# Decode attention of the first layer computed inside its projection, with re-spread cache copies and a rotated page order

## The edit

The key scores of the decode attention are now computed while the projection of layer one runs: its tiles come in the order all queries, all keys, all values; the queries of each sample are spread over the partitions by a product with a one-hot matrix, and VectorE multiplies them with the cached keys as they lie and sums over each head. The softmax and the value products follow between the tiles of the values, and the new token's row has products of its own behind the projection. The cached rows come in 24 loads of 1 MB through three slots. The first scores of both prompt attentions are issued before the last tile of the projection ahead of them, the diagonals of the first prompt attention are made by another VectorE operation, the memory-to-memory copies are spread in another way over SyncE's queue, and GpSimd's compression pages are issued as 12 to 15, then 8 to 11.

```diff
+NA = 3
+NK = 12
...
+                if k == B_AIN:
+                    j = (j // 4 % 3) * 12 + j // 12 * 4 + j % 4
...
-                if i >= 4 and shifts:
-                    d, s = shifts.pop(0)
+                if i < B_AOUT:
+                    n_copies = 1 if i >= 4 and i % 4 else 0
+                elif B_UP0 <= i < B_BIN:
+                    n_copies = 1 if i % 3 == 0 else 0
+                else:
+                    n_copies = {B_UP0 - 1: 16, B_UP1 - 1: 20}.get(i, 1 if i >= B_UP1 else 0)
+                for d, s in shifts[:n_copies]:
                     sp.dma_start(d, s).then_inc(S["copies_done"], 16)
+                del shifts[:n_copies]
...
+            def a_load(i):
+                if i == 1:
+                    ...
+                if NA <= i < NA + NK:
+                    pool.wait_ge(S["qa_read"], 2 * (i - NA) + 2)
+                elif i >= NA + NK:
+                    pool.wait_ge(S["pva_done"], i - NA - NK + 1)
+                src = a_source(i)
+                pool.dma_start(a_slot(i).rearrange("p (b n) -> p b n", b=src.shape[1]), src).then_inc(a_landed[i % NA], 16)
...
             for h in range(H):
+                if h == 2:
+                    for i in range(NA, 2 * NK):
+                        a_load(i)
...
-                cmp_loads(pool, b, range(SP_PAGES, 16), kp_landed)
+                cmp_loads(pool, b, (12, 13, 14, 15, 8, 9, 10, 11), kp_landed)
...
+            def spread_q(n):
+                g, b = n // NB, n % NB
+                pe.wait_ge(S["oneh_ready"], 3)
+                pe.wait_ge(S["rows_evac"], DC * (g + 1))
+                if n >= 2:
+                    pe.wait_ge(S["qa_read"], n - 1)
+                for x in range(2):
+                    mm = pe.matmul(bk[4 + 2 * (n % 2) + x][:, :], oneh[32 * g:32 * g + NB, b, :], rowq[32 * g:32 * g + NB, 512 * x:512 * x + 512],
+                                   start=True, stop=True)
+                mm.then_inc(S["qbc_done"], 1)
+
+            def values_a(q):
+                st, x, g = q // 6, q // 3 % 2, q % 3
+                a_arrived(pe, NK + q)
+                for j in range(NJ):
+                    mm = pe.matmul(bk[4 + 2 * st + x][32 * j:32 * j + H, :], LA[:, NJ * st + j, g, :], a_slot(NK + q)[:, 512 * j:512 * j + 512],
+                                   start=(g == 0), stop=False)
+                mm.then_inc(S["pva_done"], 1)
...
+            for s in range(72):
+                blk, half = s // 2, s % 2
+                if half == 0:
+                    pe.wait_ge(w_landed[blk % NW], 16 * (blk // NW + 1))
+                if s == 71:
+                    pe.wait_ge(S["gemm_evac"], E_AIN + 71)
+                    score_a(0)
+                tile(blk, half, E_AIN + s, hT).then_inc(S["gemm_done"], 1)
+                if held is not None:
+                    pe.wait_ge(S["gemm_evac"], E_AIN + s)
+                    rows(s - 1, *held)
+                kind, g, c = s // 24, s // 8 % 3, s % 8
+                held = ((qT[:, g, c, :], kT[:, g, c, :], vtmp[:, s % 2, :])[kind], kind > 0)
+                if 10 <= s < 10 + NG * NB:
+                    spread_q(s - 10)
+                ...
+                if s >= 61:
+                    pe.wait_ge(S["pa_ready"], 1)
+                    values_a(s - 61)
+            values_a(11)
...
+            for i in range(2 * NS):
+                st, x = i // 2, i % 2
+                for j in range(NJ):
+                    mm = pe.matmul(bk[4 + i][32 * j:32 * j + H, :], LA[0:64 + NB, NJ * st + j, 3, :], rowv[0:64 + NB, 512 * x:512 * x + 512],
+                                   start=False, stop=True)
+            mm.then_inc(S["pnew_done"], 1)
...
-            for n in range(n_sel0):
-                if n + 1 < n_sel0:
-                    turn(n + 1)
-                it, _, (g, x) = groups[n]
-                b, sq = it[1], squares(n)
-                ...
-                for i in range(4):
-                    c = 4 * x + i
-                    mm = pe.matmul(bk[4 + b % 2][:, g * H + 2 * c:g * H + 2 * c + 2], sq[:, i * P:(i + 1) * P], qbd[:, g, b, c, :],
-                                   start=True, stop=True)
-                mm.then_inc(S["sq_used"], 1)
...
-            for b in range(NB):
-                arrived(pe, ("av", b))
-                ...
-                        mm = pe.matmul(bk[6][:, (b * DC + c) * 2:(b * DC + c) * 2 + 2], src[:, g * D + c * P:g * D + (c + 1) * P],
-                                       LA[:, b, g, 2 * c:2 * c + 2], start=(g == 0), stop=(g == NG - 1))
...
+            def dots(n):
+                g, b = n // NB, n % NB
+                dve.wait_ge(S["qbc_done"], n + 1)
+                a_arrived(dve, n // 2)
+                k, scr = a_slot(n // 2)[:, (n % 2) * D:(n % 2 + 1) * D], scrs[n % 2]
+                if n >= 2:
+                    dve.wait_ge(S["qa_read"], n - 1)
+                dve.tensor_tensor(scr[:, 0:512], bk[4 + 2 * (n % 2)][:, :], k[:, 0:512], ALU.mult)
+                link(dve.tensor_tensor(scr[:, 512:D], bk[5 + 2 * (n % 2)][:, :], k[:, 512:D], ALU.mult))
+                dve.tensor_reduce(LA[:, b, g, :], scr.rearrange("p (h d) -> p h d", h=H), AX.X, ALU.add).then_inc(S["qa_read"], 1)
...
-                dve.tensor_scalar(diag_a[:, u % 2, :], ident[:, :], rc2[:, u % 4:u % 4 + 1], None, ALU.mult).then_inc(S["diag_ready"], 1)
+                dve.scalar_tensor_tensor(diag_a[:, u % 2, :], ident[:, :], rc2[:, u % 4:u % 4 + 1], ident[:, :], ALU.mult, ALU.mult).then_inc(S["diag_ready"], 1)
...
+            for s in range(72):
+                kind, g, c = s // 24, s // 8 % 3, s % 8
+                ...
+                dve.tensor_tensor((qT[:, g, c, :], kT[:, g, c, :], vtmp[:, s % 2, :])[kind], src, y_r, ALU.mult).then_inc(S["gemm_evac"], 1)
+                ...
+                if 11 <= s < 11 + NG * NB:
+                    dots(s - 11)
+                if s == 51:
+                    logits_new()
...
+                    if p == 20:
+                        pe.wait_ge(S["gates_ready"], 1)
+                        pe.wait_ge(S["gemm_evac"], E_BIN + 19)
+                        score_b(0)
+                        score_b(1)
...
```

More of the change, by code:

```diff
@@ L137, in program @@
         S = {n: ctx.enter_context(nc.semaphore(n)) for n in SEMS}
+        a_landed = [ctx.enter_context(nc.semaphore(f"a_landed{i}")) for i in range(NA)]
         w_landed = [ctx.enter_context(nc.semaphore(f"w_landed{i}")) for i in range(NW)]
@@ L336, in copy_squares @@
         def copy_squares(copy, n):
[L339 to L341 removed]
+            return copy(turned_b[:, n % NTB, :], bk[2 + n % 2][:, :])
         def freed(eng, i):
[L345 to L346 removed]
+            if i < NC:
                 eng.wait_ge(S["cg_turned"], 2 * NCG * (NB - 1))
[L348 removed]
+                return
+            it = items[i - NC]
+            if it in last_group:
                 eng.wait_ge(S["sq_turned"], last_group[it] + 1)
[L350 to L351 removed]
             else:
@@ L480, in load @@
                 it = items[i]
[L481 to L486, removed]
+                freed(pool, i)
                 dst, sem = cring[:, i % NC, :], c_landed[i % NC]
                 kind, b = it[0], it[1]
[L489 to L493, removed]
+                if kind in ("wk", "wv"):
                     for j in range(NJ):
@@ L531, in _ @@
                 ins.then_inc(S["diag_ready"], 1)
-            for i in range(2 * NB + 2, len(items)):
+            for i in range(2, len(items)):
                 load(i)
@@ L573, in _, with rows @@
             mm.then_inc(S["bias_done"], 1)
-            def rows(r, src):
+            def rows(r, src, prompt=True):
                 b = bk[2 + r % 2]
@@ L579, in rows @@
                     pe.wait_ge(S["rows_evac"], r - 1)
-                for rt in range(RT):
+                for rt in range(RT if prompt else 0):
                     pe.transpose(b[:, rt * P:(rt + 1) * P], src[:, rt * P:(rt + 1) * P], ident[:, :])
@@ L621, in score_a @@
                 mm.then_inc(S["scores_done"], 1)
+            held = None
+            for s in range(72):
[13 more added lines that the diff above has]
+                    spread_q(s - 10)
+                if s == 53:
+                    pe.wait_ge(S["smax_in"], 1)
+                    pe.transpose(bk[7][:, 0:P], mxa, ident[:, :]).then_inc(S["smax_turned"], 1)
+                if s == 55:
+                    pe.wait_ge(S["smax_diag"], 1)
+                    pe.matmul(bk[7][:, P:2 * P], ones[:, :], diag, start=True, stop=True).then_inc(S["smax_bc"], 1)
+                if s == 59:
+                    pe.wait_ge(S["smax_sum"], 1)
+                    pe.matmul(bk[7][:, 2 * P:3 * P], ones[:, :], mxa, start=True, stop=True).then_inc(S["smax_den"], 1)
+                if s >= 61:
+                    pe.wait_ge(S["pa_ready"], 1)
+                    values_a(s - 61)
+            values_a(11)
+            pe.wait_ge(S["gemm_evac"], E_AOUT)
+            rows(71, *held)
             def turn_probs(u, widths, src, diags):
```

(131 more changed lines are left out.)

354 lines of the change are left out of this document (134 added, 220 removed).

## What the kernel has to compute

```python
DIL_PATTERNS = ((128, 1), (512, 4), (2048, 16))
def mixer_a_sample(h, bufs, w_in, w_out, table):
    qkv = (h @ w_in).reshape(bsz, nt, N_DIL, 3, N_HEADS, HEAD_DIM)
    for g, (window, dil) in enumerate(DIL_PATTERNS):
        kv_all = jnp.concatenate([bufs[g], qkv[:, :, g, 1:3]], axis=1)
        o, l = dilated_group(qkv[:, :, g, 0], kv_all[:, :, 0], kv_all[:, :, 1], q_idx, window, dil, table)
        ...
        new_bufs.append(kv_all[:, kv_all.shape[1] - keep:])
    o = merge_by_denominator(outs, lses).reshape(bsz, nt, ATTN_WIDTH)
    return o.astype(h.dtype) @ w_out, new_bufs

def reference(...):
    for i in range(DEPTH):
        yp, bufs_p = mixer_a_prompt(hn_p, ...)   # layer 0; layer 1: mixer_b_prompt
        ys, bufs_s = mixer_a_sample(hn_s, ...)   # layer 0; layer 1: mixer_b_sample
        hp = hp + yp; hs = hs + ys
        hp = hp + squared_relu_mlp(rms_norm(hp, norm_mlp[i]), mlp_w_up[i], mlp_w_down[i])
        hs = hs + squared_relu_mlp(rms_norm(hs, norm_mlp[i]), mlp_w_up[i], mlp_w_down[i])
```

## Where the time went without the edit

| | |
|---|---|
| time, median of 3 runs | 2025.1 us (2023.48 to 2068.67) |
| time of the profiled execution | 2005.56 us |
| its span, granted TensorE clock | 2003.9 us, 0.884 |
| PE busy, DVE busy, ACT busy, POOL busy | 89%, 30%, 19%, 12% |
| chain that ended last, by engine | PE 67%, DMA 15%, SyncE's queue 6%, DVE 4% |
| moved by DMA | 423.49 MB |

### Its profile

The page is one execution under the profiler, slowest core; times in us unless marked ns, Lnnn a source line. Parts: engine busy times, 40 slices in busy tenths (PEclk is TensorE's granted clock), DMA queues, the critical chain, the costliest instruction groups (busy, mean ns, idle before and its releaser), DMA issues.

```text
span 2003.9 us, 25636 instructions
## 1 busy us (share of the span) xinstructions
PE 1791.2 (89%) x9383; PEld 1493.7 (75%) x9383; DVE 594.1 (30%) x1431; ACT 374.8 (19%) x1081; POOL 242.3 (12%) x378
## 2 busy tenths in 40 slices
PE   6999999998989998988899899999997654899997
PEld 5888777787989886777788787786765422688885
DVE  2111111784120032200156566523554420122001
ACT  1010101342110000000145555212542210100001
POOL 0100000221101000000000102002543334000000
PEclk8899999997555598999989899997998776899998
DMA  5799999501334599999999999393005547476441
GB/s 164 281 390 385 384 367 385 212 1 39 108 114 126 100 359 348 381 386 380 375 242 135 122 127 164 126 376 151 1 1 162 175 155 242 166 282 213 139 148 42
DMA packets 181455, 423.49 MB, mean 211 GB/s; under 512 B 12680, under 2 KB 150224, under 8 KB 178528
## 3 DMA queue, kind: packets, MB, share of 16 engines
q1 hardware_dynamic: 157056, 344.26, 51.4%
q0 software_dynamic: 20592, 67.47, 13.8%
q10 hardware_dynamic: 3696, 10.32, 1.4%
HBM read 413.87 MB, written 192.48 MB: 303 GB/s over the span
## 4 chain that ended last, share of the span: by engine, by line
PE 67%; DMA 15%; SPq 6%; DVE 4%; issue 4%; POOLq 2%; POOL 1%; ACT 1%; ACTq 0%; DVEq 0%
PE bank L588 16%; PE bank L740 8%; PE bank L753 7%; PE bank L714 4%; PE bank L632 4%; SPq L466 4%; PE bank L667 4%; PE bank L693 4%; DMA area<-cache_b_kv 3%; DMA wring<-mlp_w_down 3%; DMA wring<-mlp_w_up 3%; DMA wring<-a_w_in 2%; DMA cring<-cache_b_kv 2%; PE bank L620 2%; PE bank L771 2%
## 5 line engine op out<-in xcount | busy, mean ns | idle before, releaser
L588 PE MATMUL bank<-hT,wring 128*128 128x264 f32 (+1 forms) x1488 | 349.1, 392 | 7.3 <-DMA wring<-a_w_in 6.7
L588 PEld LDWEIGHTS bank<-hT,wring 128*128 128x128 f32 (+1 forms) x1488 | 280.5, 192 | 58.7 <-DMA wring<-a_w_in 9.7
L740 PE MATMUL bank<-hT,wring 128*128 128x264 f32 x1024 | 236.3, 394 | 12.1 <-DMA wring<-mlp_w_up 12.1
L753 PE MATMUL bank<-area,wring 128*128 128x264 f32 x1024 | 232.4, 388 | 15.7 <-DMA wring<-mlp_w_down 12.8
L740 PEld LDWEIGHTS bank<-hT,wring 128*128 128x128 f32 x1024 | 198.1, 194 | 50.0 <-issue 12.3
L753 PEld LDWEIGHTS bank<-area,wring 128*128 128x128 f32 x1024 | 193.2, 190 | 54.9 <-DMA wring<-mlp_w_down 14.1
L1549 ACT ACTIVATE turned<-xT 128x264 f32<-128x264 f32 x40 | 16.9, 423 | 700.8 <-DVE xT L1247 489.3
L667 PE MATMUL bank<-ident,cring 128*128 128x128 f32 x512 | 104.3, 358 | 31.9 <-DMA cring<-cache_b_kv 14.8
L667 PEld LDWEIGHTS bank<-ident,cring 128*128 128x128 f32 x512 | 83.9, 198 | 47.0 <-issue 25.2
L632 PE MATMUL bank<-hT,turned 128*128 128x128 f32 (+1 forms) x496 | 80.4, 306 | 14.0 <-DVE hT L1125 7.9
L372 POOL DMA_DIRECT2D cring<-cache_b_kv x128 | 70.6, 552 | 163.1 <-issue 163.1
(11 more groups left out here) (290 smaller groups left out, 2252.9 us busy)
## 6 DMA issues: line engine op xcount, KB each, us to landing
a_win_sample<-cache_a_win SPq DMA_DIRECT2D x64, 2047.0 KB, 19.9
wring<-a_w_in SPq DMA_DIRECT2D x36, 1024.0 KB, 14.7
wring<-mlp_w_up SPq DMA_DIRECT2D x32, 1024.0 KB, 8.1
wring<-mlp_w_down SPq DMA_DIRECT2D x32, 1024.0 KB, 10.0
a_win_sample<-cache_a_win SPq DMA_DIRECT2D x16, 2044.0 KB, 18.4
cring<-cache_a_win POOLq DMA_DIRECT2D x48, 512.0 KB, 5.7
cring<-cache_b_kv SPq DMA_DIRECT2D x128, 128.0 KB, 3.0
cring<-cache_b_kv POOLq DMA_DIRECT2D x128, 128.0 KB, 3.2
```

The source lines that it names most:

```text
L588: mm = pe.matmul(bk[half if bank is None else bank][0:width, 0:R], wring[:, blk % NW, c, half * P:half * P + width], rhs[:, c, :], start=( ...
L740: mm = pe.matmul(bk[half][:, 0:R], wring[:, blk % NW, c, half * P:(half + 1) * P], hT[:, c, :], start=(c == 0), stop=(c == DC - 1))
L753: mm = pe.matmul(bk[half][:, 0:R], wring[:, blk % NW, c, half * P:(half + 1) * P], upT[:, f * R:(f + 1) * R], start=(f == 0), stop=(f == F ...
```

## Measured

Faster: a run takes 10.1% less time than it did.

The kernel took 1824.1 us (median of 10 runs) against 2030.7 us of the kernel before in the same session: ratio 0.8994, 95% interval 0.8955 to 0.9032. The forecast was 1840 us, with a range of 1795 to 1890 us.

What follows compares the result with a forecast made beforehand. Bounds: TensorE busy 280.1 of 293.5 us with DMA full in the first projection, then a lone 211 us decode attention stretch. Sum: 2025 - 211 - 37 + 83 - 20 = 1840 us, 8 in 10 between 1795 and 1890 us.

Steps and rivals of the forecast that it cites:

- Main cause: Decode attention of layer one: its own 211 us stretch, all on the path, is removed.
- The price in the projection: First projection: the moved work adds 83 us together, the new row's 7 us included.
- spreading the queries: First projection: 48 products of 512 columns in two records each add 96 x 0.43 = 41 us.
- the value products: First projection: 48 products, to four column strips in turn, add 96 x 0.23 = 22 us.
- query turns: First projection: turning the queries adds 3 us.
- waits: First projection: waits for cache rows and row stores add 10 us.
- the new row: Behind the projection: the 16 value products of the new row add 7 us.
- The first MLP: First MLP: some 37 us less, the difference of the two MLPs, as only every third weight block brings a copy.
- copies in the prompt attention were counted as free: Two prompt attentions: copies leaving both stretches fall there, where the DMA idles; no time was added for them.
- the page order was counted as nothing: Compression loads: the rotated page order of GpSimd's queue changes the time by nothing.
- 20 us were put down to other things: Prompt attentions and compression: 20 us less for slow diagonals, earlier first scores and compression loads free of copies.

## Looking back

### Why the prediction came true in its sum, and not in all its steps

**Main cause, as forecast.** The time fell because the decode attention of layer one no longer has a stretch of its own. Before, it took 211 us at a granted clock of 0.51, with 384 matmul records of two columns each for the keys and as many for the values; now the projection is 57 us longer (293.5 to 350.5 us) at a clock of 0.99, since the cached keys are no longer turned and multiplied on TensorE but multiplied on VectorE, beside it. With the old spreading of the copies the projection took 359.2 us, so the moved work itself adds 66 us there, and 9 us of that came back from copies that left the stretch. With the old copies and the old page order the kernel still took only 1875.9 us against 2023.4 (ratio 0.931); this holds the moved attention, the earlier first scores and the new diagonals, which were not taken apart. The kernel before with only the new copies took 2025.1 us, the same as without them within the interval.

**The price in the projection, oversized by a third.** The forecast counted 76 us inside the projection (41 for spreading the queries, 22 for the value products, 3 for query turns, 10 for waits) and 7 us behind it for the new row; the projection became 57 us longer. Spreading the queries cost more than the 41 us said: 24 steps of 1.91 us are 46 us, and the tiles among them last 3.76 in place of 3.56 us, another 5 us. The value products cost half of the 22 us: 16 records of 512 columns took 1.84 us, 0.115 us each, so 96 take 11 us. These two errors cancel: TensorE's busy time in the projection grew by 63 us (280.1 to 343.4), as much as the two terms together had been said to cost. The 19 us too many lie in the waits. Where 10 us more were counted, TensorE's idle time fell from 13.4 to 7.1 us; with the old copies it was 13.6 us, so the loads and row stores of the moved attention added none, and the copies that left the stretch took some 6 us away.

The value products were oversized because their price was taken from a row at the lower clock. In the kernel before, the same 32 records of 256 columns took 1.93 us where the granted clock was 1.00 (1676.4 to 1678.3 us) and 3.64 us where it was 0.50 (1710.1 to 1713.6 us); the forecast used the second, in a stretch that ran at 0.99. From the first the price is 0.06 us for 256 columns and 0.12 for 512, against 0.115 measured. TensorE's timeline of the kernel before, and its busy time in these two stretches:

```profile
1676.36 1.93 PE L1011 MATMUL bank<-cring,area 128*32 128x256 f32 x32
...
1710.06 3.64 PE L1011 MATMUL bank<-cring,area 128*32 128x256 f32 x32 [5.35 <-DMA cring<-cache_b_kv]
...
1676.40:1678.30 1.90, 1.90 (x36) 0.90 (x32) 0.00 (x0) 0.00 (x0) 0.61 (x2) 1.00 0.75 243
1710.10:1713.60 3.50, 3.50 (x32) 1.34 (x32) 0.00 (x0) 0.00 (x0) 0.00 (x0) 0.50 0.00 0
```

The new row's 32 records of 512 columns took 3.6 us, half of the 7 us, for the same reason.

**The first MLP, right.** Forecast 37 us less, by the difference to the second MLP; it fell from 267 to 234.3 us, and with the copies put back on every block it was 262.6 us.

**The step that failed: copies in the prompt attention were counted as free.** The DMA engines idled there, but VectorE waits, before it overwrites a buffer in that attention, until the last prompt rows have been stored from it. The issue of 16 copies began 3 us before that store, and they share the DMA engines with it (busy share 0.97 and more): the small store of 32 KB, behind one of 1 MB, landed after 47 us, VectorE sat idle 35.3 us, and TensorE's granted clock fell to 0.50 when it had nothing to do. The attention took 164 us in place of 127. With the copies held back until the stores had landed it took 129.3 us, and the whole kernel 1788.3 us; nothing was given back in the MLP (231.4 us). So in the kernel after the re-spread copies won some 33 us in the first MLP and 9 us in the projection and lost 37 us in the attention. Put alone into the kernel before, they made the projection 12 and the MLP 35 us shorter, the attentions and output projection between them 35 us and the compression 6 us longer, which is why the whole did not change.

**The second step that failed: the page order was counted as nothing, and 20 us were put down to other things.** With the pages in the old order the compression took 283.7 us, with the rotated order 261.3 us, and the whole kernel 1852.7 against 1824.1 us. In the old order both queues issue pages for the same 16 partitions in step, one every 1.2 us each, and TensorE stands idle 18.7 us for them; with GpSimd's pages rotated by four places it never waits for one. Rotated by two places the compression took 272.9 us with 7.0 us of waiting. The Trainium skill, page "SBUF — State Buffer", section "Door 1: The DMA port swizzle", puts the 16 partitions of a page on four of 16 ports: partitions 0 to 15 on the same four as 32 to 47, and 64 to 79 on four others. By its table all eight pairs of pages share ports in the old order, four of eight with the rotation by two, none with the rotation by four, and the times 283.7, 272.9 and 261.3 us agree. So do the packets: in the two first pages of a sample, where the rotation by two shares ports but not partitions, the 4 KB packets of GpSimd's queue took 605 ns, against 596 in the old order and 485 rotated by four. It is not shown for all pages: the fifth and sixth, which should share ports as well, took 397 ns, against 418 and 407. The compression was not freed by copies that left it: with copies running in it and the rotated order it took 262.4 us. The diagonals did not get faster either. Their mean is 1244 ns with the new operation and 1180 ns with the old, because both stretch to the end of the GpSimd operation that runs beside them. The earlier first scores were not tried by themselves; with the old copies the two prompt attentions took 132.6 and 136.0 us against 127 and 134.8 in the kernel before, so no gain from them shows.

VectorE's and GpSimd's timelines of the kernel after, and in the last two rows of the kernel before, show this (start us, length us, what):

```profile
541.69 1.93 DVE L1170 SCALAR_TENSOR_TENSOR hT<-ident,small 128x128 f32<-128x128 f32 x1
...
545.77 6.76 DVE L1170 SCALAR_TENSOR_TENSOR hT<-ident,small 128x128 f32<-128x128 f32 x1
...
554.22 0.35 DVE L1170 SCALAR_TENSOR_TENSOR hT<-ident,small 128x128 f32<-128x128 f32 x1
...
541.66 1.81 POOL L540 TENSOR_TENSOR cring<-bias,mprompt 128x768 f32<-128x768 f32 x1 [5.28 <-DVE turned L1192]
543.55 8.83 POOL L543 TENSOR_TENSOR bias<-bias,mprompt 128x4096 f32<-128x4096 f32 x1
...
451.13 6.75 DVE L1125 TENSOR_SCALAR hT<-ident,small 128x128 f32<-128x128 f32 x1
...
448.98 8.83 POOL L511 TENSOR_TENSOR bias<-bias,mprompt 128x4096 f32<-128x4096 f32 x1
```

The new diagonal takes 0.35 us with GpSimd idle, and ends with GpSimd's operation where they meet; so does the old one (451.13 + 6.75 = 457.88, GpSimd's ends at 457.81). The new form reads two operands from SBUF. The Trainium skill, page "SBUF — State Buffer", section "SBUF: two separate sides", says that such an operation and a GpSimd operation that reads SBUF shut each other out for a whole instruction; the rows agree: 545.77 + 6.76 = 552.53, and GpSimd's ends at 552.38 (543.55 + 8.83).

**In sum.** The steps of the forecast make 185 us less; the two traces differ by 174 us. The projection cost 19 us less than said, the new row 3 us less and the compression gave 5 us more; against that stand the 37 us lost in the first prompt attention (less the 4 us of the new row, which lie in it), 4 us missing in the MLP and 13 us lost in the second prompt attention, at a mean granted clock of 0.82 against 0.89; the smaller stretches gave 12 us. That 1840 us came within 16 us of the median is in part luck: errors of 19 to 37 us went both ways, and the medians lie 207 us apart, over 30 us more than the two traces.

### To carry to other kernels

A stretch in which one engine does many tiny products at a low granted clock is worth moving under a stretch of long products, even if it takes more columns there: here 211 us became 66, and 57 with copies moved out of the way. When a price is taken from a row, take its granted clock with it: the same 32 records took 1.93 us at 1.00 and 3.64 us at 0.50. Before bulk copies are put where the DMA idles, look for what waits on a small store or load in that stretch, and let the copies start after it; one wait on a semaphore was worth 35 us in its stretch (164 to 129.3). Where two queues load pages into a few partitions each, see whether they write to the same partitions at the same time, and try an order in which they lie 64 apart: here 283.7 us became 261.3.

### What the runs showed that was not expected

- The order in which two queues fill the partitions set the waits: 18.7 us of idle TensorE when both write the same 16 partitions, 7.0 us when one queue is two pages ahead, none when it is four pages (64 partitions) ahead.
- The granted clock falls to 0.50 in the second prompt attention and leaves that level at very different times in kernels that do the same work there: the kernel after ran at 0.50 through the stretch 1220 to 1250 us, the one with the old copies and the old page order through 1240 to 1350 us.
